# Loads, sums and weight splits reordered around the first and the last expert of a mixture-of-experts round

**Trace summary.** How to read it: one execution, slowest core, us unless ns; L and a number is a source line. 1 busy time by engine, 2 the same in 40 slices (tenths; PEclk the granted TensorE clock), 3 DMA queues, 4 the chain that set the end, 5 groups by cost and what they waited for, 6 DMA issues and landing times.

```text
span 1443.1 us, 24031 instructions
## 1 busy us (share of the span) xinstructions
PE 1390.0 (96%) x8252; PEld 1268.8 (88%) x8252; DVE 1086.1 (75%) x1597; ACT 830.5 (58%) x1224; POOL 157.9 (11%) x175
## 2 busy tenths in 40 slices
PE   6999999899999999999999998998999999999996
PEld 6988899899999999999888998986888888888884
DVE  5678776967666664465787669665999999989996
ACT  4355557734433333343555576255888888888883
POOL 2000002401000000001000025021120121021000
PEclk9999999999999999999999999998999999999998
DMA  6443335344544444444432444477999999999991
GB/s 236 132 138 92 94 116 150 118 147 141 176 139 142 144 145 143 140 140 146 124 100 88 130 133 125 145 289 260 384 397 386 403 373 372 400 377 374 388 327 53
DMA packets 83688, 299.86 MB, mean 208 GB/s; under 512 B 9616, under 2 KB 10896, under 8 KB 83600
## 3 DMA queue, kind: packets, MB, share of 16 engines
q1 hardware_dynamic: 78192, 279.96, 55.7%
q0 software_dynamic: 5408, 18.72, 4.2%
HBM read 287.07 MB, written 11.58 MB: 207 GB/s over the span
## 4 chain that ended last, share of the span: by engine, by line
PE 79%; DVE 12%; issue 4%; ACT 3%; DMA 1%; POOL 0%; DVEq 0%; ACTq 0%; POOLq 0%
PE ps L1392 17%; PE ps L1394 17%; PE ps L1393 17%; PE ps L1683 7%; PE ps L1687 7%; PE ps L1684 7%; DVE mwlo L945 3%; DVE wlo L880 3%; ACT whi L531 1%; PE ps L1491 1%; PE ps L1507 1%; DVE hs L1093 1%; ACT mwhi L531 1%; PE ps L1467 1%; PE ps L1516 1%
## 5 line engine op out<-in xcount | busy, mean ns | idle before, releaser
L880 DVE TENSOR_TENSOR wlo<-raw,whi 128x1024 fp32r<-128x1024 f32 x232 | 288.5, 1244 | 185.3 <-ACT whi L531 184.6
L531 ACT ACTIVATE whi<-raw 128x1024 fp32r<-128x1024 f32 x216 | 228.5, 1058 | 336.3 <-PE ps L1394 332.9
L945 DVE TENSOR_TENSOR mwlo<-mraw,mwhi 128x1024 fp32r<-128x1024 f32 x293 | 348.7, 1222 | 37.4 <-ACT mwhi L531 32.7
L531 ACT ACTIVATE mwhi<-mraw 128x1024 fp32r<-128x1024 f32 x293 | 307.3, 1060 | 62.1 <-PE ps L1687 61.6
L1392 PE MATMUL ps<-xuh,whi 128*128 128x336 f32 x576 | 184.6, 320 | 11.9 <-DVE xul L892 7.5
L1393 PE MATMUL ps<-xul,whi 128*128 128x336 f32 x576 | 182.7, 317 | 0.0
L1394 PE MATMUL ps<-xuh,wlo 128*128 128x336 f32 x576 | 182.5, 317 | 0.0
L1392 PE MATMUL ps<-xnh,whi 128*128 128x336 f32 x544 | 176.7, 325 | 4.8 <-DVE wlo L880 4.0
L1394 PE MATMUL ps<-xnh,wlo 128*128 128x336 f32 x544 | 172.4, 317 | 0.0
L1393 PE MATMUL ps<-xnl,whi 128*128 128x336 f32 x544 | 172.1, 316 | 0.0
L1683 PE MATMUL ps<-mwhi,xeh 128*128 128x512 f32 x384 | 153.2, 399 | 0.0
(11 more groups left out here) (308 smaller groups left out, 2672.9 us busy)
## 6 DMA issues: line engine op xcount, KB each, us to landing
mraw<-w_moe SPq DMA_DIRECT2D x295, 512.0 KB, 8.1
raw<-w_mix SPq DMA_DIRECT2D x160, 512.0 KB, 3.6
raw<-w_ffn SPq DMA_DIRECT2D x72, 512.0 KB, 3.6
x<-x_in SPq DMA_DIRECT2D x4, 336.0 KB, 5.0
tok_d<-xt POOLq DMA_DIRECT2D x6, 224.0 KB, 5.1
ysum_d<-zero POOLq DMA_DIRECT2D x3, 448.0 KB, 10.5
ysum<-ysum_d POOLq DMA_DIRECT2D x3, 448.0 KB, 10.0
o_y<-nt SPq DMA_DIRECT2D x8, 168.0 KB, 1.9
```

The source lines that it names most:

```text
L531: return nc.scalar.activation(out, in_, ACT.Copy)
L880: v.tensor_tensor(wlo[c % SPLIT][:, :, :], raw[:, c % RING, :].rearrange("p (k n) -> p k n", n=P), f32(whi[c % SPLIT][:, :, :]), ALU.subtr ...
L945: v.tensor_tensor(mwlo[q % MRING][:, :, :], mraw[q % MRING][:, :].rearrange("p (k n) -> p k n", n=512), f32(mwhi[q % MSPLIT][:, :, :]), AL ...
```

**Starting point.**

| what | before |
|---|---|
| median of 3 runs | 1448.24 us (1447.2 to 1449.54) |
| profiled execution | 1444.89 us, span 1443.1 us |
| TensorE, VectorE, ScalarE, GpSimd busy | 96%, 75%, 58%, 11% of the span |
| granted TensorE clock, mean | 0.992 |
| a chunk's high part (ScalarE), low part (VectorE) | 1060 ns, 1222 ns |

**Task.**

```python
logits = (h @ w_router) + b_router
top_v, top_i = lax.top_k(logits, TOP_K)
top_w = jax.nn.softmax(top_v, axis=-1)
combine = sum(one_hot(top_i, N_EXPERTS) * top_w[..., None], axis=-2)
out = zeros_like(h)
for e in range(N_EXPERTS):
    out = out + combine[..., e:e+1] * ((silu(h @ w_gate[e]) * (h @ w_up[e])) @ w_down[e])
x = x + out          # then the final rmsnorm of x is the output
```

**Change tried.** The loads of chunks 19 to 23 wait for the first gather. Chunks 4 to 6 of a round are split at the beginning of the round, around the copies of the first rows, and no longer ahead of it or, for a next round, behind the last expert. In the last expert the sums are turned from the 24th chunk on and added from there; the slot product for a next round goes behind the last down products; the second half of the last expert's result is no longer split but is one plain float32 product. The second row of `keep_clock` matmuls is 18 long instead of 12.

```diff
--- before.py
+++ after.py
@@ -71,8 +71,9 @@
 RING, SPLIT = 4, 2
 MRING, MSPLIT, LEAD = 24, 8, 7
 N_OWN, N_EARLY = 2, 18
+N_NEXT = 4
 NR = 6
-N_WARM = 12
+N_WARM = (12, 18)
 
 SC_BANK = [0, 1, 4, 5, 6, 7, 2, 3]
 
@@ -183,7 +184,7 @@
         htl = [at(f"htl{i}", [P, 4, SLOTS], F32R, 41472 + 4096 * i) for i in range(2)]
         ys = at("ys", [P, D], F32, 47616)
         yeh = at("yeh", [P, D], F32R, 47616)
-        yel = at("yel", [P, D], F32R, 14848)
+        yel = at("yel", [P, 512], F32R, 14848)
         selt = at("selt", [P, T], F32R, 51712)
         lgt = at("lgt", [P, T], F32, XC_ + 10752)
         xg = [at(f"xg{i}", [P, T], F32, 152576 + 1344 * i) for i in range(2)]
@@ -357,8 +358,7 @@
                     sy.wait_ge(pe_chunk, BASE[1] + N_MIX)
                 if j == N_EARLY + 1:
                     sy.wait_ge(logits_mm, 1)
-                if j == N_EARLY + 2:
-                    sy.wait_ge(tok_written, 16 * (2 * NT + 1))
+                    sy.wait_ge(xe_loaded[0], 16)
                 sy.dma_start(mraw[j][:, :], w_moe[j]).then_inc(mraw_loaded[j], 16)
             sy.wait_ge(rounds_ready, 1)
             n_turns = sy.value_load(nit[0:1, 1:2], min_val=N_MOE // MRING - 1, max_val=3 * N_MOE // MRING - 1)
@@ -367,7 +367,7 @@
                 for j in range(MRING):
                     sy.wait_ge(mpe_chunk, i * MRING + (j + 1))
                     sy.dma_start(mraw[j][:, :], w_moe[(i + 1) % (N_MOE // MRING) * MRING + j]).then_inc(mraw_loaded[j], 16)
-            for j in range(LEAD):
+            for j in range(N_NEXT):
                 sy.wait_ge(mpe_chunk, n_turns * MRING + (j + 1))
                 sy.dma_start(mraw[j][:, :], w_moe[j]).then_inc(mraw_loaded[j], 16)
             for k in range(KD):
@@ -774,14 +774,12 @@
                 if k > 1:
                     act.wait_ge(tok_mm, k - 1)
                 nc.scalar.activation(xg[k % 2][:, :], x[:, k, :], ACT.Copy, scale=gain(3)[:, k:k + 1]).then_inc(xg_done, 1)
-                if k in (3, 5, 6):
-                    mhi({3: 2, 5: 3, 6: 4}[k])
+                if k in (3, 6):
+                    mhi({3: 2, 6: 3}[k])
                 if k == 4:
                     act.wait_ge(tok_mm, 4)
                     for t in range(NT):
                         copy(xt[0:TR, t, 0:512], ps[TOK_BANK[t]][0:TR, :]).then_inc(tok_a, 1)
-                if k == 6:
-                    mhi(5)
                 if k == 5:
 
                     nc.scalar.activation(rms3[:, 0:1], eps[:, :], ACT.Sqrt)
@@ -793,7 +791,6 @@
                                  bias=eps[0:TR, :], scale=1.0 / D).then_inc(rms3_done, 1)
             act.wait_ge(top_gap, 1)
             nc.scalar.activation(e2[0:TR, :], dlt[0:TR, :], ACT.Exp).then_inc(top_exp, 1)
-            mhi(6)
             act.wait_ge(rounds_ready, 1)
             n_rounds = act.value_load(nit[0:1, 0:1], min_val=1, max_val=3)
             first_sum = act.value_load(nit[0:1, 2:3], min_val=KD + 1, max_val=2 * (2 * KD) + KD + 1)
@@ -807,11 +804,13 @@
             def expert(e, r):
 
                 if e == 0:
+                    for q in range(N_NEXT, LEAD):
+                        mhi(q, r)
                     high_rows(0, 0, r)
                     high_rows(0, 1, r)
                 last = e == NE - 1
                 for j in range(N_EXP):
-                    if not (last and j >= N_EXP - 3):
+                    if not (last and j >= N_EXP - LEAD + N_NEXT):
                         mhi(e * N_EXP + j + LEAD, r)
                     if j in (3, 11, 23):
                         n = 3 * e + (3, 11, 23).index(j)
@@ -839,13 +838,9 @@
                         act.wait_ge(y_half, r + 1)
                     else:
                         act.wait_ge(mpe_chunk, r * N_MOE + (e * N_EXP + N_EXP))
-                    dst = yeh if last else ys
+                    dst = yeh if last and h == 0 else ys
                     nc.scalar.activation(dst[:, 512 * h:512 * h + 512], ps[2 + h][:, :], ACT.Copy,
                                          scale=scales[:, 2 * e:2 * e + 1]).then_inc(ye_hi if last else ye_done, 1)
-                if last:
-                    for j in range(N_EXP - 3, N_EXP):
-                        mhi(e * N_EXP + j + LEAD, r)
-
             with act.Fori(0, n_rounds) as r:
                 for e in range(NE):
                     expert(e, r)
@@ -1167,8 +1162,8 @@
                             v.memset(rr[:, :].bitcast(F32), 0.0).then_inc(iota_read, 1)
                         if m in (2, 3):
                             mhi_lo(m - 2)
-                        if 4 <= m:
-                            mlo(m - 2)
+                        if m in (5, 7):
+                            mlo({5: 2, 7: 3}[m])
 
                 if l == 0:
                     router_weights()
@@ -1304,7 +1299,6 @@
             v.tensor_tensor(cols[:, :, 2], cwt[rows, :], f32(cols[:, :, 1]), ALU.subtract)
             v.tensor_tensor(cols4[:, :, :, 4], per_row(rt3), f32(cols4[:, :, :, 3]), ALU.subtract).then_inc(cw_ready, 1)
             v.memset(c_a[:, :], 0.0).then_inc(round_added, 1)
-            mlo(6)
             ve.wait_ge(rounds_ready, 1)
             n_rounds = ve.value_load(nit[0:1, 0:1], min_val=1, max_val=3)
 
@@ -1317,11 +1311,14 @@
             def expert(e, r):
 
                 if e == 0:
+                    mlo(N_NEXT, r)
                     low_rows(0, 0, r)
                     low_rows(0, 1, r)
+                    for q in range(N_NEXT + 1, LEAD):
+                        mlo(q, r)
                 last = e == NE - 1
                 for j in range(N_EXP):
-                    if not (last and j >= N_EXP - 3):
+                    if not (last and j >= N_EXP - LEAD + N_NEXT):
                         mlo(e * N_EXP + j + LEAD, r)
                     if e == 0 and j == 2:
                         ve.wait_ge(cw_mm, r + 1)
@@ -1349,8 +1346,8 @@
                                         f32(hth[n % 2][:, :, :]), ALU.subtract).then_inc(ht_lo, 1)
                     if e < NE - 1 and j in (20, 28):
                         low_rows(e + 1, j // 28, r)
-                    if last and 26 <= j <= 33:
-                        m = j - 26
+                    if last and 24 <= j <= 31:
+                        m = j - 24
                         ve.wait_ge(ysum_mm, r * KD + (m + 1))
                         v.tensor_tensor(x[:, m, :], ps[5 + m % 3][:, 0:T], x[:, m, :], ALU.add).then_inc(m_add, 1)
                     if last and j == 22:
@@ -1360,20 +1357,16 @@
                         row_numbers().then_inc(pm_next, 1)
                         ve.wait_ge(pm_next, r * 2 + 2)
                         select(0)
-                    if last and j == 34:
-                        slot_rows(NE, r)
                 if last:
-                    for h in range(2):
-                        ve.wait_ge(ye_hi, r * 2 + (h + 1))
-                        v.scalar_tensor_tensor(out=yel[:, 512 * h:512 * h + 512], in0=ps[2 + h][:, :], scalar=scales[:, 2 * e:2 * e + 1],
-                                               in1=f32(yeh[:, 512 * h:512 * h + 512]), op0=ALU.mult, op1=ALU.subtract).then_inc(ye_lo, 1)
+                    ve.wait_ge(ye_hi, r * 2 + 1)
+                    v.scalar_tensor_tensor(out=yel[:, :], in0=ps[2][:, :], scalar=scales[:, 2 * e:2 * e + 1],
+                                           in1=f32(yeh[:, 0:512]), op0=ALU.mult, op1=ALU.subtract).then_inc(ye_lo, 1)
+                    slot_rows(NE, r)
                     for m in range(KD):
                         ve.wait_ge(sc_mm, r * KD + (m + 1))
                         v.tensor_tensor(x[:, m, :], ps[SC_BANK[m]][:, 0:T], x[:, m, :], ALU.add).then_inc(m_add, 1)
                     ve.wait_ge(m_add, r * (2 * KD) + 2 * KD)
                     v.memset(c_a[:, :], 0.0).then_inc(round_added, 1)
-                    for j in range(N_EXP - 3, N_EXP):
-                        mlo(e * N_EXP + j + LEAD, r)
 
             with ve.Fori(0, n_rounds) as r:
                 for e in range(NE):
@@ -1641,13 +1634,13 @@
                 ins = nc.tensor.transpose(ps[3][0:TR, 9 * t:9 * t + 9], lgt[0:9, TR * t:TR * t + TR], ident[0:9, 0:9])
             ins.then_inc(logits_mm, 1)
 
-            def keep_clock():
-
-                for n in range(N_WARM):
+            def keep_clock(count):
+
+                for n in range(count):
                     mm(ps[1][:, :], onesr[:, :], mwhi[0][:, n % 2, :], start=True, stop=True)
 
             pe.wait_ge(x_added, 3 * KD)
-            keep_clock()
+            keep_clock(N_WARM[0])
             pe.wait_ge(mask_ready, 1)
             mm(ps[4][0:TR, 0:24], trir[0:TR, 0:TR], msk[0:TR, 0:24], start=True, stop=False)
             mm(ps[4][0:TR, 8:24], onesr[0:TR, 0:TR], msk[0:TR, 0:16], start=False, stop=False)
@@ -1665,7 +1658,7 @@
 
             pe.wait_ge(sel_built, 1)
             slot_rows(0).then_inc(idx_mm, 1)
-            keep_clock()
+            keep_clock(N_WARM[1])
 
             def turn_rows(e, f, r):
 
@@ -1783,34 +1776,39 @@
```

(25 more changed lines are left out.)

**Effect.** The edit saved 0.89% of the run time.

The changed kernel takes 1435.87 us (median of 4 runs, 1435.18 to 1437.6) against 1448.89 us before on the same chips (1447.2 to 1449.92): a ratio of 0.9911, 95% interval 0.9895 to 0.9926, or 13.0 us.

The account below looks back on a forecast made before the run. TensorE was taken to set the pace except where it stands still, at the expert round's beginning and the last expert's end. Gains of 3.5 and 4.5, together 8 us, gave 1440.2 us, range 1436.3 to 1444.5.

Parts of the forecast that it names:

- both places: TensorE's waits at the expert round's beginning (gathered rows) and the last expert's end (VectorE): gains 3.5 and 4.5 us.
- the beginning, sized at 3.5 us: Start of the expert round: rows there about 3.5 us sooner; clock gain about 1 us, splits charged 1 us.
- low clock against splits: Expert round's beginning: TensorE keeping its clock worth about 1 us, three ScalarE splits ahead of row copies charged 1 us.
- the end, sized at 4.5 us: End of last expert: about 4.5 us freed, costs 1.2 and 0.5, two waits given back; gain 4.5 us.
- The freed waits: End of last expert: sums added two chunks earlier and slot product moved behind free about 4.5 us.
- a cost of 1.2 and 0.5: End of last expert: plain float32 second half of the scatter costs 1.2 us, the moved slot product 0.5.
- a return of 0.92: End of last expert: ScalarE's three splits no longer stand before the squares, giving back a 0.92 us wait.
- a short wait that was given no size: End of last expert: the wait for the second low half, also given back, with no size stated.
- The other side that was named: Gather no sooner, VectorE's additions delay the last hidden split, float32 products remain: 1450 us; slower given 0.02.

**Why the gain was 13 us and the forecast 8.**

The main cause: TensorE stood still or ran at half its clock in two places, ahead of the first expert's rows and ahead of the last 24 products of the last expert, and the change closes both: the first gather landed in 4.5 us instead of 8.18, and the wait ahead of the last 24 products fell from 3.10 us to 0.18. Against 1448.16 us of the kernel before on the same chips, the kernel took 1442.17 with the chunk loads alone put behind the first gather (4.9 us less by the ratio of the runs), 1441.76 with the end alone reordered (5.8 less), and 1446.02 with the three splits alone moved (2.0 less). Together 12.7, each part uncertain by 1.4 to 2.1, and the whole change, 1435.87 against 1448.89, is worth 12.9 by its ratio of 0.9911. The whole change without the order of the loads took 1444.40 against 1449.20.

**Right: both places, and why they close.** The prediction said that the gather of the first rows would land in about 4.6 instead of 8.18 us once the chunk loads no longer ran beside it. It landed in 4.5, and in 4.2 with the loads alone put behind it; in all six traces in which the loads ran beside it, it took 8.1 to 8.25 us. That it shares the DMA engines with those loads fits the Trainium skill, "DMA: Bandwidth & Descriptors", section "Queues, rings and completion order": each DMA engine goes round robin between the queues it has work for. The traces fit: 8.1 to 8.25 us in company, 4.2 to 4.5 alone, for the same 512 KB. It also said that the wait of 3.10 us for VectorE's additions and the low clock behind it would go. The wait is 0.18 us now and the last 24 products take 5.75 us instead of 7.08. Not parted by any run: the one load that was beside the rows' writes from the four beside the gather, and the earlier additions from the moved slot product.

**Wrong: the beginning, sized at 3.5 us.** In the traces the stretch from the turned logits to the slot product (the small matmul for row numbers and scales) behind the first expert's fourth chunk took 23.8 to 26.1 us (mean 24.8 of five traces) with the old order of loads and the short rows of clock-keeping matmuls, and 19.0 and 19.4 with the new: 5.6 us. The gather itself gave 3.8 of it, where 3.5 was said. The rest came from two terms that the sum held at nothing, one by leaving it out, the other (low clock against splits) by letting 1 us cancel 1 us.
- One was missing: the rows' own writes to DRAM. Before, chunk 19 went out as soon as the logits were there, beside the last of these writes, and the gather has to wait for them. It was issued 0.9 to 2.1 us (mean 1.5) behind its index with the old order, 0.44 with the new: 1.0 us. In the trace that the forecast was read from, this was 0.92, the least of six, and the index seemed to be what released the gather. But there, too, the last write landed at 988.5 us and the gather went out at 989.30, the same 0.8 us behind the last write as in the other five.
- The low clock was set at "about 1 us", from a trace in which the first three products ran at it. Of four other executions with the old order of loads and the short rows, two had two or three such products and two had nine. With 30 clock-keeping matmuls instead of 12 in the old kernel, and nothing else changed, the clock was up when the rows landed, and the kernel took 1446.24 us against 1449.20, by the ratio 1.9 us less (0.1 to 3.6); in the traces the low clock cost 0.9 to 2.3 us between the landing and the fourth chunk.

Against these stood the splits on ScalarE, charged 1 us. They do stand ahead of the rows' copies: the rows landed at 993.9, TensorE began to turn them at 994.3, ScalarE's copy began at 995.46 and the first product at 996.17. From the landing to the slot product behind the fourth chunk the changed kernel takes 8.25 us, where the old order averaged 8.9 and the old order with a warm clock took 7.4. So about 0.8 us of the clock's gain is spent again: some 0.4 because the last clock-keeping matmuls run past the landing (to 994.3), some 0.5 because the first copy begins 1.18 us after the turning does, with the splits ahead of it, and 0.69 in the old order with the warm clock. What is left of clock and splits is 0.7 us, where the forecast set one against the other at 1 us each. Gather, writes and this rest come to 3.8 + 1.0 + 0.7 = 5.5 of the 5.6.

**Wrong: the end, sized at 4.5 us.** From that slot product to the end of the span it took 437.1 us before and 431.2 after: 5.9. The freed waits were sized right: 3.10 + 0.33 - 0.18 of idle time and 1.33 of low clock, 4.6 where 4.5 was said. (The 0.33 is the wait for an addition ahead of the last sums.) What failed are the terms set against them: a cost of 1.2 and 0.5 against a return of 0.92 and a short wait that was given no size. As written they leave 4.5 only if that wait was worth 0.8 us; in the trace it was 0.33, so that the sum for the end should have said 4.05. In fact these terms gained 1.0:
- The slot product for a next round, moved behind the down products, was charged 0.5 us. But it had stood in the chain before as well, at 0.60 us and the low clock; at the full clock it takes 0.23 now, 0.37 less.
- The plain float32 product of the second half costs 1.0 us (2.26 for four products against about 1.25 for eight passes), but the wait for the second low half (0.33) and, with the splits gone from ScalarE, the wait ahead of the squares' products (0.92) go with it: without the slot product, the way from the last of the 24 products to the first square's product is 3.60 us against 3.98. The squares' products themselves take 4.53 us in the chain against 4.80. The plain product was not what gained here: with the three splits alone moved and both halves of the result still split, the way from the last of the 24 to the first square's product took 3.06 us, so against that the plain half cost about 0.5 us.

The freed waits and these terms come to 5.6; the other 0.3 us are spread over the stretch and not accounted for.

**Wrong: one execution taken for the usual one.** The sum came from the rows of an execution of 1444.89 us and was subtracted from a median of 1448.24. The runs of the unchanged kernel spread from 1445 to 1451 us, and the traced one was at the fast end in all that varied: it had the logits turned early (982.1 us, the other traces 982.7 to 985.4), its gather was held the least, and its low clock was among the shortest. The early start has nothing to do with the change and cancels out. The hold and the low clock do belong to it: the change takes away just the places that vary, so that the median gains more than that trace shows. That is the smaller part of the miss: the two stages of that very trace and the trace after differ by 4.44 and 5.93 us, 10.4 together, where 8 was forecast; the means of all traces differ by 11.5.

Mean stage against mean stage, the traces account for 5.6 + 5.9 = 11.5 us of the 12.9; the rest lies inside the interval (10.7 to 15.2) and stays open, and so does what varies ahead of the turned logits.

The other side that was named, 1450 us with a gather that lands no sooner, did not come: 7.6 us was the median of all nine gathers, most of which have chunk loads beside them, and without these the first takes 4.5. That VectorE's earlier additions would delay the last hidden split by as much as TensorE saved did not come either: TensorE waits 0.18 us for it.

**What to carry to other kernels.**

A transfer that the next stage waits for should go out with nothing beside it (here 4.2 to 4.5 us against 8.1 to 8.25): let the bulk loads wait for it when they have time to spare, and look for the transfers that it waits for itself (here the writes of the rows that it reads) as well. Taking a wait off TensorE paid twice here: 3.10 us of wait, and 1.3 to 2.7 us of half clock among the 24 products behind it, which differed from execution to execution. Before a gain is summed from one trace, its time is to be set beside the median, and the stages that vary from run to run are to be known, because a change that removes such a stage gains its mean and not what one trace shows.

**What the runs showed of the hardware.**

- How long TensorE stays at 1.2 GHz after a wait is not fixed. With a wait of 3 to 6 us for the rows ahead, two, three or nine products of 512 columns took 0.42 us or more before they fell to 0.23; at the end, behind the same wait of 3.10 us, the chain shows five, seven or twelve pieces of 0.43. The Trainium skill, "TensorE: Matmul & The Clock Gate", section "What's actually happening", says the same of a kernel's first matmuls ("the same kernel measures 6, 11, or 14 cold-MMs"); here it is seen in the middle of a kernel and moves its time by up to 2 us. Nor does the low clock always begin with the work: with the loads alone moved, the granted clock was 0.99 for the first 1.5 us behind the wait of 3.10 us and 0.50 for the next 3.3.
- Keeping the clock up took matmuls nearly to the end of the wait: in the old order of loads, the clock was at its full level when either row of matmuls ended, but 18 that ended 3.2 us before the rows were turned left the turning at 1.97 us for eight, and 30 that ended 1.4 us before left it at 1.09.
- The last three writes of 224 KB to DRAM landed within 3.0 to 4.6 us in the traces with the new order of loads; with one more 512 KB load beside them the last of them took 5.7 to 6.7 us, and the gather went out 0.8 us after it.
